# Opening of a two-block network in float32: other order of the first loads, the norm steps and the column sums

## What was changed

The load of `c` is the first of the sync queue, into a place of its own, and waits for no clearing of the buffer; the second half of `x` moves from the scalar queue to the sync queue, behind the first slab of `ada_w`. VectorE takes the variance of the first norm after the first slab's sum (before: within the second) and the reciprocal within the second (before: within the third). It makes shift and scale of group 0 between the two first `lo` chunks (before: behind both). ScalarE copies three groups of transposed `x` ahead of the first `hi` chunk (before: one), and TensorE transposes all five ahead of the first column sums (before: three). Six blocks (before: four) begin with group 0 alone, so the order of chunks, the slabs and the places of later column sums shift; the last four sums of `ada_w` (`"s"`) are spread over earlier slabs, and the transposes of the spatial weights stand three blocks apart (before: two).

```diff
-GROUPS, LATE = 8, 4
-GROUP_AFTER = {4: 1, 14: 2, 24: 3, 36: 4, 46: 5, 58: 6, 66: 7}
-SUMMED_AFTER = (3, 4, 5, 6, 8, 9, 11, 12, 14, 15, 16, 17, 19, 20, 21, 22, 25, 26, 27, 28, 29, 30, 31, 32)
+GROUPS, LATE = 8, 6
+GROUP_AFTER = {5: 1, 12: 2, 22: 3, 34: 4, 46: 5, 56: 6, 63: 7}
+SUMMED_AFTER = (3, 4, 5, 6, 8, 9, 10, 11, 13, 14, 15, 16, 18, 19, 21, 22, 24, 25, 26, 27, 28, 29, 30, 31)
+LAST_SUMMED_AFTER = (33, 34, 36, 37)
...
-    order = [(j, 0) for j in range(LATE)] + [(4, 0), (5, 0), (4, 1), (5, 1)] + [(j, h) for j in range(6, PHASE_W) for h in range(2)]
+    order = [(j, 0) for j in range(LATE)] + [(LATE + e, h) for h in range(2) for e in range(2)]
+    order += [(j, h) for j in range(LATE + 2, PHASE_W) for h in range(2)]
...
-SPATIAL_AFTER = tuple(next(q for q, c in enumerate(OPENING) if c.turn == 2 * PHASE_W + j and c.ends) for j in range(0, 8, 2))
+SPATIAL_AFTER = tuple(next(q for q, c in enumerate(OPENING) if c.turn == 2 * PHASE_W + j and c.ends) for j in range(0, PHASE_W, 3))
...
-        if FIRST - PHASE_W <= w < FIRST - PHASE_W + LAST_A:
-            slabs.append(("s", w - FIRST + PHASE_W))
+        if w in LAST_SUMMED_AFTER:
+            slabs.append(("s", LAST_SUMMED_AFTER.index(w)))
...
+        c_rows = acc_s[0:KT, 0:P]
...
-            sp.wait_ge(set_up, 2)
             ra, rb = tf[:, 0, 0:P], tf[:, 0, P:2 * P]
-            sp.dma_start(ra[A_C:A_C + 16], d["c"].rearrange("a (r q) -> (a r) q", q=P)).then_inc(first_landed, 16)
+            sp.dma_start(c_rows, d["c"].rearrange("a (r q) -> (a r) q", q=P)).then_inc(first_landed, 16)
...
                 if r == 1:
+                    sp.dma_start(x[:, 1, :], d["x"][0, P:2 * P, :]).then_inc(x1_landed, 16)
+                    sp.wait_ge(set_up, 2)
                     for place, source in small:
...
-            for t in range(T):
-                act.dma_start(x[:, t, :], d["x"][0, t * P:(t + 1) * P, :]).then_inc(x_landed, 16)
+            act.dma_start(x[:, 0, :], d["x"][0, 0:P, :]).then_inc(x_landed, 16)
...
-            act.wait_ge(x_landed, 32)
-            act_squares(act, n, lambda t: x[:, t, :])
+
+            def first_x(t):
+
+                act.wait_ge((x_landed, x1_landed)[t], 16)
+                return x[:, t, :]
+
+            act_squares(act, n, first_x)
...
-            x_turned(0)
+            for g in range(3):
+                x_turned(g)
             hi_next(act, n, 0)
             hi_next(act, n, 1)
-            x_turned(1)
             modulated(0)
             hi_next(act, n, 2)
-            for g in range(2, 5):
+            for g in range(3, 5):
                 x_turned(g)
-            group_at = {c + (c > 4): g for c, g in GROUP_AFTER.items()}
+            group_at = {c + (1 if g > 1 else -1): g for c, g in GROUP_AFTER.items()}
...
             ada_sum(dve, n, 0, acc, early)
+            first_var()
             dve.wait_ge(vec_turned, 2)
...
-            ada_sum(dve, n, 1, acc, early, between=first_var)
-            ada_sum(dve, n, 2, acc, early, between=first_rstd)
+            ada_sum(dve, n, 1, acc, early, between=first_rstd)
+            ada_sum(dve, n, 2, acc, early)
...
-            ready = {c + 3 - (c == 4): g for c, g in GROUP_AFTER.items()}
+            ready = {c + (3 if g > 1 else 1): g for c, g in GROUP_AFTER.items()}
...
                     opening_lo(2 * w)
+                    if w == 0:
+                        modulated(0)
                     opening_lo(2 * w + 1)
                     if w == 0:
-                        modulated(0)
+                        split(0)
...
-                    ada_sum(dve, n, slab[-1], out_, early, between=(lambda: split(0)) if slab == ("a", 1, 0) else None)
+                    ada_sum(dve, n, slab[-1], out_, early)
...
-            x_turned(2)
+            for g in range(2, 5):
+                x_turned(g)
+            unread(0, 4)
             pe_ada(pe, n)
-            x_turned(3)
-            x_turned(4)
-            unread(0, 3)
+            unread(0, 5)
```

More of the change, by code:

```diff
@@ L395, in build @@
         small_landed, x_landed, gain_landed, rows_landed = (sem(k) for k in ("small_landed", "x_landed", "gain_landed", "rows_landed"))
-        first_landed, constants_landed = sem("first_landed"), sem("constants_landed")
+        first_landed, constants_landed, x1_landed = sem("first_landed"), sem("constants_landed"), sem("x1_landed")
         set_up = sem("set_up")
@@ L907, in _ @@
                 if ends:
-                    if m == PHASE_W + 8:
+                    if m == PHASE_W + 4:
                         act.dma_start(ws[:, :, :], d["sgu_w_s"][0].rearrange("g t s -> t g s")).then_inc(ws_landed, 16)
@@ L2589, in _ @@
             pe.wait_ge(first_landed, 32)
-            nc.tensor.transpose(ps[:, 3, 0:16], tf[0:16, 0, 0:P], cst[0:16, C_ID:C_ID + 16]).then_inc(vec_turned, 1)
+            nc.tensor.transpose(ps[:, 3, 0:16], c_rows, cst[0:16, C_ID:C_ID + 16]).then_inc(vec_turned, 1)
             pe.wait_ge(small_landed, 128)
```

## What the kernel has to compute

```python
cond = jax.nn.silu(c)
mod = cond @ ada_w[i] + ada_b[i]
shift, scale, gate = jnp.split(mod, 3, axis=-1)
h = rms_norm(x, pre_g[i]) * (1 + scale[:, None, :]) + shift[:, None, :]
...
u, v, z = jnp.split(h @ w_in, 3, axis=-1)
u = jax.nn.gelu(u, approximate=False)
v = layer_norm(jax.nn.gelu(v, approximate=False), norm_g)
...
vm = jnp.einsum('gts,bnsgc->bntgc', w, vb) + b_s.T[:, :, None]
```

## Baseline

| | |
|---|---|
| time, median of 3 (lowest to highest) | 2481.63 us (2479.88 to 2483.56) |
| profiled execution: its time, its span | 2477.93 us, 2476.1 us |
| PE busy in the span | 2433.2 us (98%) |
| DVE, ACT, POOL busy | 1889.0, 1399.4, 442.0 us |
| DMA share and rate, 0 to 25 us | 0.98, 354 GB/s |
| DMA share and rate, 25 to 50 us | 1.06, 378 GB/s |
| PE busy of 0 to 25, 25 to 50, 50 to 75 us | 5.00, 23.97, 25.00 us |
| PE busy of 150 to 200, 250 to 300 us | 48.95, 48.52 us |
| granted TensorE clock in all these stretches | 1.00 |

### Profiler output for the unedited kernel

One profiled execution on the slowest core, in us unless ns is written; L12 is line 12 of the kernel. 1 busy time (PEld: TensorE's weight loads), 2 busy tenths in 40 slices (PEclk: granted clock), 3 DMA queues, 4 the chain that ended last, 5 costly groups with the idle time before them and its releaser, 6 DMA issues.

```text
span 2476.1 us, 31108 instructions
## 1 busy us (share of the span) xinstructions
PE 2433.2 (98%) x11597; PEld 2018.7 (82%) x11597; DVE 1889.0 (76%) x2295; ACT 1399.4 (57%) x1934; POOL 442.0 (18%) x298
## 2 busy tenths in 40 slices
PE   6999999999999999998999999999999999999999
PEld 5888888888887989887888888888888888888887
DVE  7899798977777787866655555557988878788884
ACT  6655765444447555555566676755655545555553
POOL 0264563111020000110000000043111021111111
PEclk9999999999999999999999999999999999999999
DMA  9999677978784877754555556455465555646454
GB/s 364 321 341 349 237 256 273 336 283 290 271 313 149 246 212 220 233 208 149 167 173 163 177 153 183 157 187 187 155 236 170 204 187 191 217 170 221 170 203 154
DMA packets 370999, 549.47 MB, mean 222 GB/s; under 512 B 31405, under 2 KB 158129, under 8 KB 370225
## 3 DMA queue, kind: packets, MB, share of 16 engines
q1 hardware_dynamic: 368688, 539.54, 64.6%
q10 hardware_dynamic: 1824, 6.04, 0.7%
q0 software_dynamic: 352, 2.11, 0.2%
HBM read 545.53 MB, written 2.11 MB: 221 GB/s over the span
## 4 chain that ended last, share of the span: by engine, by line
PE 88%; DVE 8%; ACT 2%; issue 1%; DMA 1%; SPq 0%; POOL 0%; DVEq 0%; ACTq 0%; POOLq 0%
PE ps L2393 48%; PE ps L2398 24%; DVE lo L1305 3%; PE ps L2423 2%; PE ps L2419 2%; PE ps L2420 2%; DVE ps L1330 1%; PE ps L2379 1%; PE ps L2378 1%; PE ps L2380 1%; DVE lo L1282 1%; DMA raw<-in_sgu_w_in 1%; PE ps L3007 1%; PE ps L2655 1%; ACT hi L630 1%
## 5 line engine op out<-in xcount | busy, mean ns | idle before, releaser
L1305 DVE TENSOR_TENSOR lo<-raw,hi 128x1024 fp32r<-128x1024 f32 x550 | 706.9, 1304 | 350.8 <-ACT hi L630 350.2
L630 ACT ACTIVATE hi<-raw 128x1024 fp32r<-128x1024 f32 x550 | 571.3, 1051 | 431.3 <-PE ps L2398 352.7
L2393 PE MATMUL ps<-hi,a_hi 128*128 128x512 f32 (+1 forms) x2016 | 798.6, 396 | 2.1 <-issue 0.9
L2393 PE MATMUL ps<-hi,a_lo 128*128 128x512 f32 (+1 forms) x2016 | 785.6, 390 | 0.0
L2398 PE MATMUL ps<-lo,a_hi 128*128 128x512 f32 (+1 forms) x2016 | 539.0, 389 | 1.5 <-DVE lo L1305 1.5
L616 ACT ACTIVATE hi<-raw 128x1024 fp32r<-128x1024 f32 x339 | 358.2, 1060 | 292.7 <-PE ps L2398 255.2
L1282 DVE TENSOR_TENSOR lo<-raw,hi 128x1024 fp32r<-128x1024 f32 x339 | 424.4, 1272 | 107.2 <-ACT hi L616 105.0
L2393 PEld LDWEIGHTS ps<-hi,a_hi 128*128 128x128 f32 x2016 | 378.7, 188 | 85.1 <-issue 5.3
L2398 PEld LDWEIGHTS ps<-lo,a_hi 128*128 128x128 f32 x2016 | 378.4, 188 | 81.1 <-DVE lo L1305 1.9
L2393 PEld LDWEIGHTS ps<-hi,a_lo 128*128 128x128 f32 x2016 | 378.9, 188 | 74.4
L2393 PE MATMUL ps<-hi,b_hi 128*128 128x512 f32 x880 | 347.4, 395 | 0.6 <-ACT y L1015 0.3
(11 more groups left out here) (351 smaller groups left out, 2436.6 us busy)
## 6 DMA issues: line engine op xcount, KB each, us to landing
raw<-in_sgu_w_in SPq DMA_DIRECT2D x88, 1024.0 KB
raw<-in_ada_w SPq DMA_DIRECT2D x64, 1024.0 KB
raw<-in_w_up SPq DMA_DIRECT2D x64, 1024.0 KB
raw<-in_w_down SPq DMA_DIRECT2D x64, 1024.0 KB
raw<-in_w_in SPq DMA_DIRECT2D x42, 1024.0 KB
raw<-in_ada_w SPq DMA_DIRECT2D x64, 512.0 KB
raw<-in_sgu_w_out SPq DMA_DIRECT2D x32, 1024.0 KB
raw<-in_w_in SPq DMA_DIRECT2D x128, 256.0 KB
```

Source lines behind the costliest of these rows:

```text
L630: nc.scalar.activation(hi[:, q % CHUNKS, 0:width], raw[:, r % RAWS, q % 2 * CW:q % 2 * CW + width], ACT.Copy).then_inc(hi_ready, 1)
L1305: nc.vector.tensor_tensor(lo[:, q % CHUNKS, 0:width], raw[:, r % RAWS, q % 2 * CW:q % 2 * CW + width], hi[:, q % CHUNKS, 0:width].bitcast( ...
L2393: nc.tensor.matmul(ps[:, 2 * s + t, 0:width], x[:, k0 + j, t * P:(t + 1) * P], hi[:, c, w], start=begins, stop=False)
```

## Expected

PE was taken as full after the opening, so only its wait for the first left operand and two later waits could shrink: 1.9 us plus 1.6 us, sum 3.5 us (0.14%), giving 2478.1 us, between 2474 and 2482.

## On the chip

Run time stayed within half a per cent, up by 0.25%.

The kernel after took 2487.16 us (median of 18 runs, 2484.02 to 2492.72), the kernel before 2480.86 us (median of 18): ratio 1.0025 [1.0018, 1.0032], about 6 us slower. The profiled execution of after took 2485.36 us with a span of 2483.5 us, 7.4 us more than that of before. All of it arises in the opening: the first matmul of the spatial mix behind the opening starts at 310.3 us before and at 317.6 us after. The two profiled executions lie 2.9 and 1.8 us under the medians of their kernels, so the spans differ by 1.1 us more than the medians do (6.3 us).

A forecast was written before the change was run, and what follows sets the result against it.

The forecast's parts named there:

- The start: Opening, up to the end of `a_lo`, the first left operand (29.40 us before): 1.9 us sooner, about 27.6 us.
- The later waits: PE's later waits, 1.5 us on a `lo` chunk and 0.9 us on spatial weights: 1.6 of 2.4 us saved.
- The way named for slower: 25 to 75 us: PE catches up with slabs, a group's sums late, gain and 3 us lost, 2485 us; slower 0.07.

## Looking back

### Why the prediction was wrong

The forecast was 2478.1 us, 3.5 us faster than the time given before; the kernel became about 6 us slower (1.0025 [1.0018, 1.0032]).

**The main cause.** The change moves the sums of `ada_w` ahead in VectorE's stream of work, with the loads of their slabs, and asks for most of their column sums up to three chunks sooner, in a stretch in which VectorE is full already (97.26 us busy of 100 between 125 and 225 us before, 98.34 after); and besides it puts an eviction, ScalarE's step that empties a finished block, behind a wait. Each of the two alone leaves a loss. With the evictions taken out of that wait alone, the kernel took 1.0026 [1.0016, 1.0036] of the time of before, no less than the whole change; with the sums put back alone 1.0011 [1.0002, 1.0020]; with both 0.9999 [0.9990, 1.0008]. The start of the change alone took 0.9998 [0.9988, 1.0007], all the rest of it 1.0023 [1.0013, 1.0034]. That VectorE's time, and not the order of the loads, is what makes an earlier sum dear is read from the traces and not tried by itself.

**How it comes to 7 us.** Before, PE meets the first `lo` chunk behind all 36 sums at chunk 80 and waits 1.48 us for it, to 263.00. After, all sums stand ahead of chunk 76; PE waits there to 259.41, only 3.59 us sooner, with four chunks of 2.72 us more to do: 10.88 - 3.59 = 7.29 us, against 7.4 us between the two spans (6.3 us between the medians). With the evictions taken out of their wait, chunk 8 began 6.3 us sooner (53.70 in place of 60.01 us), but PE could go on at chunk 76 only at 259.32, and 0.1 us of it was left at chunk 81. The point is not fixed, since what VectorE reads also comes from loads and ScalarE: with the wait filled by matmuls PE went on at chunk 76 at 260.78, and with the sums put back alone the last sum ended at 267.41 us, where it ended at 261.44 before.

**The start, forecast 1.9 us.** In kind right: the first chunk started at 27.98 in place of 29.51 us, 1.53 us. What was left out is that the next chunk needs copies that ScalarE makes behind a chunk of the second slab, which lands at 30.3 us in both kernels; 0.54 us was left there. Nor does every execution have the 1.53 us: with the start alone, and with evictions and sums put back, the first chunk of the profiled execution started at 29.21 and 29.14 us, with matmuls of 0.63 us in place of 0.39; why is open.

**The later waits, forecast a gain of 1.6 us.** This is the step that failed. It took two waits of PE, 1.5 us on a `lo` chunk and 0.9 us on the spatial weights, as waits that the new order removes, and put the cost of that order at nothing. With the new order alone, and the start as before, the kernel took 2488.1 us, about 6 us more than before. The 0.9 us did go. The 1.5 us were, as the traces read, the mark of a full engine: a sum is the same work wherever it stands, and standing earlier it delays an earlier `lo` chunk. PE waited on `lo` three times in its place (1.7 us), on `hi` (1.1 us) and on sums (0.6 us), each at an earlier chunk, where more of PE's work is still to come.

**The order of ScalarE's steps, in the forecast at nothing.** It was in the diff and not followed: with six early blocks chunk 4 ends its block, and its eviction stands behind a step that waits for column sums which PE makes only after chunk 5. That cost 3.21 us idle and, at the lower granted clock (0.60 and 0.55), 2.57 us more in chunk 6. Filling the idle time with matmuls kept the clock at 1.00 and chunk 6 at 2.82 us, so the fall came of the idle time.

**The way named for slower.** The forecast's counter-case had a group's sums late and PE behind its slabs between 25 and 75 us, with 2485 us, outside its own range. Sums late is what happened. In the kernel after the loss on the eviction covers them in that stretch; with the evictions taken out of the wait they showed there too: PE waited 2.2 us for the sums of group 2, to 69.95 us, and chunk 13 took 4.42 us at the lower clock (0.64). Otherwise the place was another, chunks 40 to 76, and the engine VectorE, of which the sum of the forecast held nothing behind the start.

### What to carry to other kernels

Where a helper engine, here VectorE, is full, ask of a move not which wait it removes but at which point of the main engine's work the helper's stream now has to be done: the end is the latest of (time at which the helper reaches that point, plus the main work left behind it). If the move changes the order of loads too, a run that moves the one without the other is needed to tell them apart. A wait that a change removes may be covered by another that is nearly as long; take out both, and each alone, before a cause is named. When a block ends earlier than it did, look up where its eviction stands in the order of the engine that makes it, and what that engine waits for in front of it.

### What the runs showed of the hardware

A `lo` chunk on VectorE takes longer beside an addition of GpSimd. In the run with the evictions taken out of their wait, VectorE's timeline has

```profile
202.60 1.22 DVE L1315 TENSOR_TENSOR lo<-raw,hi 128x1024 fp32r<-128x1024 f32 x1
...
206.64 2.18 DVE L1315 TENSOR_TENSOR lo<-raw,hi 128x1024 fp32r<-128x1024 f32 x1
```

and GpSimd's, which is idle from 201.60 to 206.44 us,

```profile
206.44 3.53 POOL L2240 TENSOR_TENSOR v<-v,stage 128x512 f32<-128x512 f32 x2 [4.84 <-ACT stage L653]
```

In the kernel before, the 49 `lo` chunks of the opening that overlap such an addition by more than 0.2 us took 1.72 us on the mean, and the other 47 took 1.22 us: by estimate (49 times 0.5 us) some 24 us of VectorE's time, and part of why it is full. The Trainium skill, page "SBUF — State Buffer", section "Who interferes with whom", says that a VectorE instruction with two SBUF inputs contends with a GpSimd instruction that reads SBUF, since its second input comes through the shared read interface; the trace agrees in kind (2.18 against 1.22 us). No run here moved the additions to another engine.
